# Single-condition modulation sums for chunks 5 to 8 of the last layer, and attention probabilities weighted in place and turned by transpositions

### Which function is being tuned?

```python
for i in range(DEPTH):
    last = i == DEPTH - 1
    ml = jnp.split((jax.nn.silu(c) @ w_ada[i] + b_ada[i])[:, None, :], N_MOD, axis=-1)   # latents
    mc = jnp.split(jax.nn.silu(c_ctx) @ w_ada[i] + b_ada[i], N_MOD, axis=-1)             # context
    xl, xc = trunk_layer(xl, xc, ml, mc, ...)

def trunk_layer(xl, xc, ml, mc, ...):
    sh1l, sc1l, g1l, sh2l, sc2l, g2l, sh3l, sc3l, g3l = ml
    sh1c, sc1c, g1c, sh2c, sc2c, g2c, sh3c, sc3c, g3c = mc
    ...
    xl = xl + g2l * mix_l
    xl = xl + 0.5 * g3l * swiglu_2(modulate(rmsnorm(xl, norm_w[2]), sh3l, sc3l), ...)
    if not last:
        xc = xc + g2c * mix_c
        xc = xc + 0.5 * g3c * swiglu_2(modulate(rmsnorm(xc, norm_w[2]), sh3c, sc3c), ...)
```

### Which lines change?

Two edits. In the last layer's first feed-forward, where modulation tiles 24 to 71 of that layer are made, chunks whose first tile is 40 or higher are summed for one condition instead of two: ten of sixteen chunks (the last two of the first turn and the eight of the second). The addition of the bias is cut accordingly. In attention VectorE multiplies the probabilities in place by the inverse sums, over 512 or 256 columns, in place of making the 128-column diagonal; TensorE then turns them by a transposition instead of a matmul with the diagonal. The diagonals' buffer and the wait of VectorE for its release are gone.

```diff
--- before.py
+++ after.py
@@ -260,7 +260,6 @@
         VH, _ = at("mla_v", 2048, [P, 4, 512], F32, g_at + 8192)
         PR, _ = at("mla_probs", 2048, [P, 4, 512], F32, ring_at)
         PT = [at(f"mla_probs_t{i}", 1024, [P, 2, 4, P], F32, w)[0] for i, w in enumerate((mx_at + 512, g_at + 10240))]
-        DG, _ = at("mla_sum_diagonals", 512, [P, 4, P], F32, mx_at)
         XT, _ = at("final_rows", 2048, [P, 2, D], F32, g_at)
         XF, _ = at("final_columns", 2048, [P, KT, SEQ], F32, g_at + 2048)
 
@@ -325,7 +324,7 @@
             "latent_squares latent_sums latent_roots latent_diagonal latent_spread latent_scaled latent_high latent_split "
             "key_rope_turned key_rope_made key_rope_spread conv_made conv_high "
             "q_rope_turned q_rope_made v_ready v_copied "
-            "att_scores att_max att_negmax att_exp att_inverse att_diagonal att_turned att_copied att_done att_high "
+            "att_scores att_max att_negmax att_exp att_inverse att_weighted att_turned att_copied att_done att_high "
             "h_turned h_row_high h_row_split router_exp "
             "moe_products moe_routed "
             "moe_picked moe_gathered moe_x_high moe_x_split moe_up_part moe_silu moe_hidden "
@@ -465,7 +464,13 @@
                     "(h k p) (g c n) -> g c h p k n", p=P, k=4, g=turns, n=ADA_COLS)
 
             def conds_of(self, g, c):
+
+                if self.name == "ffna.1" and self.first % 72 + g * self.n + ADA_TILES * c >= 5 * KT:
+                    return 1
                 return self.conds
+
+            def both(self, g):
+                return ADA_TILES * sum(self.conds_of(g, c) == 2 for c in range(self.per))
 
             def chunk(self, g, c):
                 return g * self.per + (self.chunks + c)
@@ -1459,12 +1464,11 @@
                     if 1 <= n <= len(pairs):
                         j, t, k0 = pairs[n - 1]
                         for i in (2 * n - 2, 2 * n - 1):
-                            pe.wait_ge(S["att_diagonal"], first + i + 1)
+                            pe.wait_ge(S["att_weighted"], first + i + 1)
                             if i >= 2:
                                 pe.wait_ge(S["att_copied"], first + i - 1)
                             for k in range(4 - k0):
-                                x = mm(PS[5 + i % 2][:, k * P:(k + 1) * P], PR[:, i % 4, k * P:(k + 1) * P], DG[:, i % 4, :],
-                                       start=True, stop=True)
+                                x = pe.transpose(PS[5 + i % 2][:, k * P:(k + 1) * P], PR[:, i % 4, k * P:(k + 1) * P], tab("ident"))
                             x.then_inc(S["att_turned"], 1)
                     if n >= 2:
                         j, t, k0 = pairs[n - 2]
@@ -2165,10 +2169,16 @@
                                 tt(MOD1[:, g * n_ada + 48:(g + 1) * n_ada + 48], PS[4][:, 0:n_ada],
                                    col("ada_b", 48 + g * n_ada, n_ada), ALU.add).then_inc(mod_ready, 1)
                             else:
-                                bias = COLS[:, bass.ds(g * n_ada + (COL["b_ada_2"] + x.first), n_ada)]
-                                tt(MOD2[:, bass.ds(g * n_ada + x.first, n_ada), :],
-                                   PS[4][:, 0:2 * n_ada].rearrange("p (a b) -> p a b", b=2),
-                                   bias.unsqueeze(2).broadcast_to([P, n_ada, 2]), ALU.add).then_inc(mod_ready, 1)
+                                at0, b0, both = x.first + g * n_ada, COL["b_ada_2"] + x.first + g * n_ada, x.both(g)
+                                if both < n_ada:
+                                    i = tt(MOD2[:, at0 + both:at0 + n_ada, 0],
+                                           PS[4][:, 2 * both:2 * n_ada].rearrange("p (a b) -> p a b", b=2)[:, :, 0],
+                                           COLS[:, b0 + both:b0 + n_ada], ALU.add)
+                                if both:
+                                    i = tt(MOD2[:, at0:at0 + both, :],
+                                           PS[4][:, 0:2 * both].rearrange("p (a b) -> p a b", b=2),
+                                           COLS[:, b0:b0 + both].unsqueeze(2).broadcast_to([P, both, 2]), ALU.add)
+                                i.then_inc(mod_ready, 1)
 
                 for g in range(turns):
                     turn(g, not last or g + 1 < turns)
@@ -2837,9 +2847,7 @@
                             dve.wait_ge(S["att_exp"], first + i + 1)
                             dve.reciprocal(SMALL[:, 12 + q:13 + q], SMALL[:, 8 + q:9 + q]).then_inc(S["att_inverse"], 1)
                             dve.wait_ge(S["att_inverse"], first + i + 1)
-                            if i >= 4:
-                                dve.wait_ge(S["att_turned"], first + i - 3)
-                            ts(DG[:, q, :], tab("ident"), SMALL[:, 12 + q:13 + q], None, ALU.mult).then_inc(S["att_diagonal"], 1)
+                            ts(PR[:, q, 0:w], PR[:, q, 0:w], SMALL[:, 12 + q:13 + q], None, ALU.mult).then_inc(S["att_weighted"], 1)
                     if n in (1, 2):
                         conv_split(n + 1)
                     if n >= 2 and (n - 1) % per == 0:
```

### What does the profiler show before the change?

The page is one execution under the profiler, slowest core; times in us unless marked ns, Lnnn a source line. Parts: engine busy times, 40 slices in busy tenths (PEclk is TensorE's granted clock), DMA queues, the critical chain, the costliest instruction groups (busy, mean ns, idle before and its releaser), DMA issues.

```text
span 3043.9 us, 42647 instructions
## 1 busy us (share of the span) xinstructions
PE 2904.1 (95%) x17305; PEld 2498.7 (82%) x17305; DVE 1839.4 (60%) x2914; ACT 1197.1 (39%) x1723; POOL 0.2 (0%) x4
## 2 busy tenths in 40 slices
PE   6999999989999999899999999999999999989999
PEld 5889998879998677688887777888878888877998
DVE  4657778655546566576575365554547757656554
ACT  4345453444444444422223344422224222245544
POOL 0000000000000000000000000000000000000000
PEclk9999999979999999899999999999999999999999
DMA  9738766366777777465461212444434636422564
GB/s 309 257 118 237 225 216 202 125 191 194 227 208 288 274 302 290 111 185 159 141 203 49 80 63 56 135 135 114 144 96 144 199 111 182 129 80 79 154 178 131
DMA packets 557033, 511.40 MB, mean 168 GB/s; under 512 B 14307, under 2 KB 533542, under 8 KB 556710
## 3 DMA queue, kind: packets, MB, share of 16 engines
q1 hardware_dynamic: 477350, 390.56, 41.7%
q10 hardware_dynamic: 79488, 118.11, 12.1%
HBM read 507.57 MB, written 1.05 MB: 167 GB/s over the span
## 4 chain that ended last, share of the span: by engine, by line
PE 86%; ACT 5%; DVE 4%; DMA 2%; issue 1%; SPq 1%; ACTq 0%; DVEq 0%
PE bank L751 24%; PE bank L753 23%; PE bank L752 23%; PE bank L1002 3%; PE bank L895 2%; DMA weights_raw<-in_moe_w 2%; ACT ring L1568 2%; PE bank L1466 1%; PE bank L1457 1%; PE bank L779 1%; PE bank L951 1%; PE bank L953 1%; PE bank L952 1%; DVE weights_split L2029 1%; PE bank L1478 1%
## 5 line engine op out<-in xcount | busy, mean ns | idle before, releaser
L751 PE MATMUL bank<-hn_split,weights_split 128*128 128x256 f32 (+1 forms) x3008 | 1015.4, 338 | 62.2 <-DVE hn_split L2075 34.0
L752 PE MATMUL bank<-hn_split,weights_split 128*128 128x256 f32 (+1 forms) x3008 | 998.3, 332 | 0.0
L753 PE MATMUL bank<-hn_split,weights_split 128*128 128x256 f32 (+1 forms) x3008 | 997.9, 332 | 0.0
L2029 DVE TENSOR_TENSOR weights_split<-weights_raw,weights_split 128x1024 fp32r<-128x1024 f32 (+2 forms) x520 | 673.2, 1295 | 226.5 <-ACT weights_split L1514 225.7
L1514 ACT ACTIVATE weights_split<-weights_raw 128x1024 fp32r<-128x1024 f32 (+2 forms) x520 | 577.7, 1112 | 569.5 <-PE bank L753 528.7
L751 PEld LDWEIGHTS bank<-hn_split,weights_split 128*128 128x128 f32 x3008 | 583.7, 194 | 141.8 <-issue 69.4
L752 PEld LDWEIGHTS bank<-hn_split,weights_split 128*128 128x128 f32 x3008 | 584.2, 194 | 51.3 <-issue 1.9
L753 PEld LDWEIGHTS bank<-hn_split,weights_split 128*128 128x128 f32 x3008 | 583.2, 194 | 51.5
L751 PE MATMUL bank<-hidden_split,weights_split 128*128 128x256 f32 (+1 forms) x1144 | 382.0, 334 | 0.0
L753 PE MATMUL bank<-hidden_split,weights_split 128*128 128x256 f32 (+1 forms) x1144 | 380.0, 332 | 0.0
L752 PE MATMUL bank<-hidden_split,weights_split 128*128 128x256 f32 (+1 forms) x1144 | 379.8, 332 | 0.0
(11 more groups left out here) (405 smaller groups left out, 2855.9 us busy)
## 6 DMA issues: line engine op xcount, KB each, us to landing
weights_raw<-in_w_ffn_in SPq DMA_DIRECT2D x176, 512.0 KB, 5.2
ada_halves<-in_w_ada ACTq DMA_DIRECT2D x96, 768.0 KB, 4.8
weights_raw<-in_moe_w SPq DMA_DIRECT2D x80, 704.0 KB, 6.5
ada_halves<-in_ada_w ACTq DMA_DIRECT2D x54, 768.0 KB, 4.9
weights_raw<-in_moe_w SPq DMA_DIRECT2D x66, 512.0 KB, 5.3
weights_raw<-in_w_in SPq DMA_DIRECT2D x60, 512.0 KB, 5.5
expert_down<-in_moe_w SPq DMA_DIRECT2D x25, 1024.0 KB, 5.4
weights_raw<-in_w_ffn_out SPq DMA_DIRECT2D x32, 768.0 KB, 4.8
```

What stands on the lines that cost most here:

```text
L751: mm(ps, wh, xh, start=first, stop=False)
L752: mm(ps, wh, xl, start=False, stop=False)
L753: return mm(ps, wl, xh, start=False, stop=last)
L2029: tt(split_view(slot, 1, kts, n), raw, split_view(slot, 0, kts, n).bitcast(F32), ALU.subtract)\
```

### How fast was the old version?

| What | Before |
|---|---|
| Median of three runs | 3051.75 us (3050.82 to 3053.11) |
| The profiled execution's own time | 3045.71 us |
| Its span | 3043.9 us |
| Granted TensorE clock, mean | 0.972 |
| TensorE matmul busy | 2904.1 us (95%) |
| VectorE busy | 1839.4 us (60%) |
| ScalarE busy | 1197.1 us (39%) |
| Chain that ended last: TensorE / ScalarE / VectorE / DMA | 86% / 5% / 4% / 2% |
| Matmul records of line 1466 | 320 |
| Stretch 1788 to 1811 us (attention, first layer): busy TensorE / VectorE / ScalarE | 21.26 / 16.59 / 14.83 us of 23.00 |
| Stretch 2400 to 2500 us (last layer's first feed-forward): the same | 99.99 / 58.25 / 24.07 us of 100.00 |

### What happened to the run time?

Faster: a run takes 0.63% less time than it did.

The changed kernel took 3030.09 us in the median of four runs (3029.28 to 3034.2), against 3051.28 us (3047.07 to 3053.11) for the kernel before on the same chip: a ratio of 0.9937, 95% interval 0.9924 to 0.995. By the ratio that is 19.2 us less, with 15.3 to 23.2 us inside the interval; the two medians stand 21.2 us apart. Gains of whole kernels are given by the ratio from here on.

The account below looks back on a forecast made before the run. The prediction took TensorE to bound both attention and modulation. Its terms, 17.4 - 1.5 + 6.15, were summed to 22 us less, giving 3030 us, range 3024 to 3039 us, with faster at 0.94.

Parts of the forecast that it names:

- The transposition's pace: Attention in both layers: a transposition starts every 0.115 us against 0.224 us per turning matmul; 160 of them save 17.4 us.
- The deduction for VectorE: First-layer attention: 1.5 us taken off the gain for rounds in which a turn waits for its weighting.
- VectorE would be nearly full: First-layer attention: weighting adds 0.5 us a round, leaving VectorE 18.2 us of work in about 18.8 us.
- The durations of the weighting: Attention's product on VectorE: estimated 480 ns for 512 columns and 350 ns for 256, in place of 287 ns.
- The modulation sums: Last layer's first feed-forward: ten chunks lose half of their six column sums, 1.23 us a chunk on the chain; 6.15 us.
- The rest of the step: Modulation: the 80 VectorE operations that vanish lie beside a full TensorE and give nothing.
- The way to the other side: Attention: weighting in place ties one chain; 0.9 us wait in each of 24 steps returns 22 us, 3052 us; within 0.2% 0.05.
- attention's term: Attention in both layers: 17.4 us from 160 transpositions less 1.5 us for turns that wait for their weighting.

### Why was the prediction right in its sum, and where a term was not?

**The outcome and its cause.** The change made the kernel 19.2 us faster (ratio 0.9937, 0.9924 to 0.995); 3030.09 us was measured where 3030 us was forecast. The cause is that TensorE, on which the time hangs in both stages, has less to do. It turns the attention probabilities by transpositions in half the time: the attention edit alone took 9.8 us off (ratio 0.9968, 0.9957 to 0.9979). And it sums ten chunks of modulation vectors for one condition instead of two: that edit alone took 6.7 us off (0.9978, 0.9969 to 0.9988).

**The transposition's pace.** The forecast read from other transpositions of the kernel that one starts every 0.110 to 0.124 us, against 0.224 us for the matmul with a diagonal. In the changed attention four take 0.44 us in the first layer, and eight 0.88 us in the last. That the transposition alone is the gain is shown by the kernel that weights in place but turns by a matmul with the identity: 3049.41 us, ratio 1.0005 (0.9995 to 1.0015), with turns of 1.79 us for eight as before. The Trainium skill, page "Perfetto Trace Analysis", section "Transposes", asks for a transposition in place of a matmul wherever the operation is one; the trace agrees with 0.11 us against 0.224 us.

**The deduction for VectorE: the term that was mis-sized.** The forecast gave the 160 transpositions 17.4 us and took 1.5 us off for rounds in which a turn waits for its weighting, since VectorE would be nearly full in the first layer. From the first scores to ScalarE's last high part the first layer's attention fell from 63.0 to 56.7 us and the last layer's from 39.3 to 33.6 us, 12.0 us in all. So 5.4 us of the 17.4 did not come, in place of 1.5. The largest piece is in the first layer: four of its steps went from 14.53 to 12.64 us, where 11.82 us is possible with VectorE's work in another order. That other order made the first layer's attention 2.7 us shorter (54.0 us). The remaining 2.7 us lie at the ends of the two stages. There TensorE's wait ahead of the first turn grew by 0.2 us in each layer (3.28 to 3.49 and 0.96 to 1.16 us), as the first weighting is longer and nothing covers it; and in the last layer's last step, where the chain goes over VectorE's row maxima and ScalarE, 4.27 us passed from the scores to the turn (2784.51 to 2788.78) in place of a step's 3.81. The first layer's start runs at a lower clock too, before as after: behind TensorE's wait ahead of the first turn the granted clock was 0.50, the level of 1.2 GHz, from 1791 to 1793 us before and from 1796 to 1798 us after. There eight turning matmuls took 3.54 us instead of 1.79 before, and a step's two score matmuls 3.16 us instead of 1.91 after. Whether that costs the changed kernel more or less than the old one, and the rest of the 2.7 us, was not taken apart.

**And its reason was wrong.** The reason given was that VectorE would be nearly full, 18.2 of 18.8 us. The stretch from which this was worked out, 1788 to 1811 us, held the start of the stage too, with its waits and its lower clock; in four steady steps VectorE was busy 9.57 of 14.53 us before and 10.40 of 12.64 us after. What held these steps up was mostly the order of its work. Once per head pair VectorE waits for ScalarE's high part, then subtracts for 0.69 us, and only then takes the next row maximum, on which the next exponentials, weightings and turn depend. With the weighting cut to 128 columns VectorE was 1.0 us less busy in four steps, and these still took 12.44 us. With that wait and subtraction moved behind the next two row maxima and the weighting at full width they took 11.82 us, with VectorE busy for 10.29 of them, and 11.80 us with both. The width thus costs 0.2 us in four steps while the order stands, and nothing once it is mended. Before the change the same order did no harm in these steps: TensorE needed 14.53 us for them, and the chain held nothing else.

**The durations of the weighting.** The forecast estimated 480 ns for the weighting of 512 columns and 350 ns for 256; 487 and 353 ns were measured. These two give 0.52 ns a column for a product by a per-partition scalar from SBUF, while the row maximum out of PSUM takes 0.69 us for 512 columns and 0.42 us for 256, 1.05 ns a column. The Trainium skill, page "VectorE: DVE Perf Modes", section "The perf-mode tier table (the rule you actually need)", gives a 32-bit product by a scalar in SBUF twice the rate of a reduction; the trace agrees.

**The modulation sums.** The forecast took half of the 1.23 us that a chunk's column sums have in the chain, ten times, 6.15 us. Chunks with one condition stand 17.02 us apart and those with two 17.72, so ten are worth 7.0 us, and 6.7 us were timed. The chain's own entry fell by 0.67 us, from 1.23 to 0.56: six records cost a little less than half of twelve. The rest of the step held: the 80 VectorE operations that vanished (0.61 us and less each) gave nothing that shows.

**The way to the other side.** As a way to no gain the forecast named a wait of 0.9 us in each of the 24 steps, along the chain of exponential, product, turn and copy. It did not occur: the first layer's steady part lost 0.8 us in four steps, and the last layer's steady steps kept TensorE's pace at 3.81 us.

**How the sum came out.** By the stretches the change is worth 12.0 + 7.0 = 19.0 us, beside 19.2 us by the ratio. The forecast's 22 us was 3 us over that, because attention's term (17.4 - 1.5 = 15.9 us) was 3.9 us too large and the modulation's 0.85 us too small. That the median fell on 3030 us all the same is luck: the medians stand 21.2 us apart, 2 us more than the ratio says, and one kernel's runs span 5 to 6 us.

### What carries over to other kernels?

A matmul with a diagonal that only turns a tile and scales it is worth splitting where TensorE limits: here the transposition ran in half the time, and the scaling fitted for the most part into VectorE's free time. When the limiting engine is made faster, add up not only the busy time of the next engine but follow one turn of its order: a wait that it takes early, for work that nobody needs soon, can set the pace once the limit comes near it. Moving it behind what the next step needs brought these steps back to TensorE's pace (12.64 to 11.82 us). Where sums for a result that is never read stand on the limiting engine, price them by the distance between their neighbours in the chain with and without them.

### What did the runs show of the hardware?

In the steady steps of attention a 32-bit matmul of 128 columns left two records and took 0.224 us (eight in 1.79 us); a transposition of the same tile left one and took 0.11 us (eight in 0.88 us). The identity as the moving operand did not make the matmul faster: eight took 1.79 us, as with the diagonals. TensorE's granted clock stayed at 1.00, the level of 2.4 GHz, in the stretch from 1814.62 to 1827.26 us, with 24 transpositions among its work and one idle moment of 0.66 us. At the start of the first attention it fell: before the change TensorE stood idle for 3.28 us (to 1789.74), and from 1791 to 1793 us the granted clock was 0.50, the level of 1.2 GHz. Ahead of the last layer's first turn, where TensorE stood idle for 0.96 us, it stayed at 1.00.
